# The fourth tile's norm passes behind the products of the normalised o, and 1 - f on ScalarE

## The chip, the cores and the metric

One Trainium2 chip, all 8 cores of it. Each core runs the same program on its own share: 4 of the 32 prompt sequences (2048 positions each) and 2 of the 16 sample sequences (16 positions each). Nothing is exchanged between cores. The metric is the device time in microseconds of the slowest core.

## What is computed

The reference is one layer and a final norm, on a prompt and on a short sample (cut to what matters here):

```
mod = silu(c) @ w_ada + b_ada;  shift, scale, gate = split(mod, 3)
h = rmsnorm(x, norm_g) * (1 + scale) + shift            # D = 1024
u, v, ga, qb, fb, ib, gb = split(h @ w_in)              # 7 x 512 columns
v = layernorm(v, ln_v_g, ln_v_b)
sp = masked w_sp @ v (chunks of 128 positions) + b_sp
a_out = u * sp * silu(ga)
f = lb + (1 - lb) * sigmoid(fb);  k = 1 - f;  log_f = log(f)
b = cumsum(log_f) in blocks
q_dec = silu(qb) * exp(b);  k_inv = k * exp(-b)
o = masked(q_dec k_inv^T) i + q_dec S;   S = exp(b_last) * S + k_end^T i
b_out = rmsnorm(o, gnorm_g) * silu(gb)
x = x + gate * (concat(a_out, b_out) @ w_out)
y = rmsnorm(x, g_final) * (1 + scale_f) + shift_f
```

Outputs are y, the states S and the normalised v of the sample. The lower bound lb comes from a softmax of lb_logits; f is formed as C0 + C1 * tanh(fb / 2), with C0 and C1 (and NC1 = -C1) as columns of one value per partition, so k = 1 - f is C1 + NC1 * tanh(fb / 2).

## The kernel before

**Groups and turns.** A core's 8192 prompt rows are worked in 16 groups of 512 rows (numbers 0 to 15, four tiles of 128 rows each); group 16 holds the sample rows in a single tile of 64 rows. One call of `pe_iter`, `act_iter`, `dve_iter` and `pool_iter` is one turn, with the number `it` of its group g. A turn works on three or four groups at once: the input projection and the u, v and f parts of group g; the state, attention and output projection of p = g - 1; the final norm and output of q = g - 2; and the first norm of group g + 1, whose tiles are then turned into HT by DMA transposes for the next turn. After turn 15 a tail finishes groups 15 and 16. Weights are cast to bf16 in turns 0 and 1 (`dve_cast_w`, `pool_cast_w`, `dve_cast_f`), and w_out is multiplied by the gate of a sequence into WOG in turn 1 and again in turns 5, 9 and 13 (`dve_wout`).

**Order.** Each engine has its program written out by hand and runs it in that order. Engines wait for each other by semaphores, one for each kind of step; `at(g, h)` is the value after step h of group g.

**The first norm.** Each tile t of group g + 1 is loaded into XU, ScalarE sums its squares (`act_sq`), GpSimd makes the inverse root (`pool_rstd`, tiles 0 to 2 together and tile 3 by itself, between its second and third output add `pool_y`), and VectorE makes two passes over 128 x 1024 elements: `dve_xm` (line 954, times RSTD and the row GB) and `dve_h` (line 962, plus the row SHB, to bf16). Then `sp_ht` transposes the tile into HT. In most turns the passes of tiles 0 to 2 lie among the state updates `dve_st`, and those of tile 3 follow the last of the output products `dve_fin` (line 1006) and stand ahead of the first u product. In turns 5, 9 and 13, called late, the XU tiles hold w_out first, and all four pairs of passes lie further behind. No tile but tile 0 exists in group 16, so turn 15 has no passes for tiles 1 to 3.

**The part around the change.** For each of four channel groups VectorE multiplies u with the gate (`dve_u`, line 1056) and makes the v norm product of the mixed v into SPb (`dve_sp`, line 1068, in the KI tile); GpSimd multiplies both into MIXA (`pool_mixa`). For each of four heads h of group g ScalarE makes log f (`act_ln`, line 695), VectorE the running sum (`dve_scan`, line 1082) and k = 1 - f in place in TH (`dve_kk`, line 1090), ScalarE the exponentials (`act_e`, lines 702 and 703), GpSimd KI and QD (`pool_kq`, lines 1375 and 1377). For group p, TensorE makes o (`pe_o`), ScalarE squares it (`act_osq`, line 720), TensorE takes the mean square by a matmul with a constant (`pe_ms`), in two pairs, heads 0 and 1 and heads 2 and 3; ScalarE makes the inverse root (`act_rl`, `act_re`, lines 730 and 736), and VectorE the product (`dve_rn`, lines 1099 and 1100) into MIXB. Then come the output matmuls (`pe_out`) and the residual adds (`dve_xr`, line 1120).

**Banks.** TensorE has eight result banks. `take` hands them out in a ring and lets TensorE wait until the bank's last reader is done. The first bank for a mean square is the one that the first u matmul used eight takes earlier, so it waits for `dve_u(g, 0)`; the third one waits for `dve_u(g, 3)`. The second and third output bank wait for `dve_rn(p, 2)` and `dve_rn(p, 3)`, and the next turn's v matmuls for the first four residual adds.

**SyncE** issues nearly all DMAs, in one order: in a turn the KT transpose of group p (which waits for all of its KI), the loads of the next XU tiles (or of w_out and the gate in late turns), outputs, residual inputs, and then the HT transposes of group g + 1 (each waits for its tile's `dve_h`).

The part of `dve_iter` in question is this, in the kernel before:

```
        dve_fin(dve, q, 3)
        if not late:
            dve_xm(dve, g + 1, 3)
            dve_h(dve, g + 1, 3)
        dve_modr(dve, it, 2)
        dve_vf(dve, g)
        dve_cast_w(dve, it, 5)
        dve_u(dve, g, 0)
        dve_sp(dve, g, 0)
```

## Time and profile before

| what | value |
|---|---|
| runs timed | 1464.7, 1467.02, 1577.45 us |
| median of these | 1467.02 us |
| profiled execution's own time | 1464.38 us |
| its span, slowest core (core 1) | 1462.7 us |
| spans of all cores | 1452.9 to 1462.7 us |
| TensorE matmuls busy | 1243.2 us (85%) |
| VectorE busy | 1061.4 us (73%) |
| GpSimd busy | 760.1 us (52%) |
| ScalarE busy | 695.5 us (48%) |
| chain that ended last: TensorE, VectorE | 52%, 21% |
| mean granted TensorE clock, core 1 | 0.920 |

The busy times are sums over the span; the chain of work that ended last is followed back from the last instruction, and its shares say on which engine it ran. The granted clock is a share of full speed: 1 is 2.4 GHz, one half is 1.2 GHz. The profile shows only execution on the slowest core. In its rows PE is TensorE, DVE VectorE, ACT ScalarE, POOL GpSimd, SPq SyncE's queue, and L954 is line 954 of the kernel. The engines' names for operations are those of the profile; bank numbers and some other numbers are left out of its names.

### The profile page before, as it was taken

Reading aid. Unit: us, or ns where it says so; the run is one execution under the profiler, and the core shown is the slowest. Engines: PE = TensorE matmul, PEld = TensorE weight load, DVE = VectorE, ACT = ScalarE, POOL = GpSimd, SP = SyncE. Lnnn points to the kernel's source line nnn. Section 1 sums busy time; section 2 is a strip of 40 time slices with the busy share of each in tenths; the row PEclk is TensorE's granted clock in tenths of the full one; section 3 lists DMA queues with packets and bytes.
Section 4 is the critical chain, followed back from the end, with each engine's and each line's share of the span. In section 5 each row is a group of like instructions: output and inputs, shape, how many; then the busy total and the mean of one; then the engine's idle time right before and its main releaser. Section 6 shows DMA issues by size and latency. Waiting matters only on the chain.

```text
span 1462.7 us, 21478 instructions; the slowest of 8 cores (1452.9 to 1462.7 us)
## 1 busy us (share of the span) xinstructions
PE 1243.2 (85%) x6786; PEld 572.2 (39%) x6786; DVE 1061.4 (73%) x1527; ACT 695.5 (48%) x1193; POOL 760.1 (52%) x565
## 2 busy tenths in 40 slices
...
GB/s 290 217 286 122 174 187 226 84 131 108 130 87 136 132 200 120 83 147 85 155 47 128 211 152 80 144 101 127 77 137 173 159 130 130 62 115 31 106 171 78
DMA packets 157729, 199.63 MB, mean 136 GB/s; under 512 B 107306, under 2 KB 111402, under 8 KB 156596
## 3 DMA queue, kind: packets, MB, share of 16 engines
...
q8 instruction: 59, 0.97, 0.3%
...
## 4 chain that ended last, share of the span: by engine, by line
PE 52%; DVE 21%; DMA 9%; issue 9%; POOL 5%; ACT 2%; SPq 1%; DVEq 0%; ACTq 0%; POOLq 0%
PE bank L271 52%; DVE XU L954 5%; DVE X L1006 3%; DMA WOG<-w_ada 2%; POOL X L1324 2%; DVE E L1082 2%; DVE ST L1048 1%; DVE SG L1056 1%; DVE KI L1068 1%; DVE MIXB L1100 1%; DMA X<-w_in 1%; DVE KT L1099 1%; POOL RSTD L1295 1%; DVE ATT L1017 1%; DVE XU L962 1%
## 5 line engine op out<-in xcount | busy, mean ns | idle before, releaser
L271 PE MATMUL bank<-HT,Win 128*128 128x512 bf16 (+1 forms) x2720 | 624.9, 381 | 35.4 <-DVE SG L1056 11.1
L271 PEld LDWEIGHTS bank<-HT,Win 128*128 128x128 bf16 x2720 | 249.2, 101 | 324.0 <-issue 72.4
L271 PE MATMUL bank<-Win,HT 128*128 128x512 bf16 (+1 forms) x1040 | 251.9, 398 | 19.2 <-DMA HT<-XU 16.2
L1343 POOL TENSOR_TENSOR SBF<-ST,DEC 128x512 bf16<-128x512 f32 x124 | 183.0, 1478 | 61.3 <-DVE ST L1048 55.2
L1324 POOL TENSOR_TENSOR X<-X,SHF 128x1024 f32<-128x1024 f32 x64 | 165.9, 2602 | 77.8 <-DVE X L1006 77.8
L1048 DVE SCALAR_TENSOR_TENSOR ST<-ST,DEC,bank 128x128 f32<-128x128 f32 x496 | 138.7, 340 | 72.0 <-PE bank L271 69.8
L1364 POOL TENSOR_TENSOR MIXA<-SG,KI 128x512 bf16<-128x512 f32 (+1 forms) x68 | 104.3, 1537 | 135.3 <-DVE KI L1068 135.3
L271 PEld LDWEIGHTS bank<-Win,HT 128*128 128x128 bf16 (+1 forms) x1040 | 104.8, 102 | 145.6 <-issue 43.1
L271 PE MATMUL bank<-WOG,MIXA 128*128 128x512 bf16 x512 | 129.7, 392 | 20.7 <-DVE WOG L996 15.6
L1375 POOL TENSOR_TENSOR KI<-TH,EI 128x512 bf16<-128x512 f32 (+1 forms) x68 | 92.0, 1353 | 89.7 <-ACT EI L702 85.5
L954 DVE SCALAR_TENSOR_TENSOR XU<-XU,RSTD,GB 128x1024 f32<-128x1024 f32 x64 | 112.6, 1759 | 20.6 <-POOL RSTD L1295 14.7
L271 PE MATMUL bank<-WOG,MIXB 128*128 128x512 bf16 x512 | 127.2, 387 | 0.0
L1006 DVE SCALAR_TENSOR_TENSOR X<-X,RST,GF 128x1024 f32<-128x1024 f32 x64 | 120.0, 1895 | 5.2 <-POOL RST L1433 4.2
L1120 DVE TENSOR_TENSOR X<-bank,X 128x512 f32<-128x512 f32 x128 | 84.7, 685 | 42.3 <-PE bank L271 39.6
L1082 DVE TENSOR_TENSOR_SCAN E<-BM,EI 128x512 f32<-128x512 bf16 x64 | 98.5, 1539 | 16.7 <-ACT EI L695 16.7
L962 DVE TENSOR_TENSOR XU<-XU,SHB 128x1024 bf16<-128x1024 f32 x64 | 107.9, 1686 | 1.4
L637 ACT ACTIVATE TH<-bank 128x512 f32<-128x512 f32 (+1 forms) x68 | 39.0, 583 | 113.4 <-PE bank L271 113.3
L1377 POOL TENSOR_TENSOR QD<-Q,E 128x512 bf16<-128x512 f32 (+1 forms) x68 | 91.1, 1340 | 0.0
L702 ACT ACTIVATE EI<-E 128x512 f32<-128x512 f32 (+1 forms) x68 | 41.2, 606 | 104.7 <-DVE E L1082 104.6
L653 ACT ACTIVATE SGB<-bank 128x512 bf16<-128x512 f32 (+1 forms) x68 | 39.1, 575 | 97.6 <-PE bank L271 97.5
L271 PEld LDWEIGHTS bank<-WOG,MIXA 128*128 128x128 bf16 x512 | 50.6, 100 | 85.8 <-issue 32.1
L1302 POOL TENSOR_SCALAR LNV<-MV 128x4 f32<-128x4 f32 (+1 forms) x17 | 3.3, 193 | 151.7 <-DVE MV L972 151.7
...
## 6 DMA issues: line engine op xcount, KB each, us to landing
...
```

The source lines that it names most:

```text
L271: return nc.tensor.matmul(out, lhsT, rhs, start=start, stop=True, skip_group_check=True)
L954: nc.vector.scalar_tensor_tensor(v, v, RSTD[:TS, t:t + 1], two(GB[:TS, :]), ALU.mult, ALU.mult)._wait_ge(s_rstd.sem, s_rstd.at(g, t // 3)) ...
L962: nc.vector.tensor_tensor(two(hx(t)[:TS]), xu(g, t)[:TS], two(SHB[:TS, :]), ALU.add)._wait_ge(s_xm.sem, s_xm.at(g, t)).then_inc(s_h.sem, 1)
L1006: nc.vector.scalar_tensor_tensor(xr(q, t), xr(q, t), RST2[:TS, t:t + 1], GFS if GR[q].smp else GF[:], ALU.mult, ALU.mult)._wait_ge(s_rst2. ...
L1048: i = nc.vector.scalar_tensor_tensor(ST[n % 2][:, h, :], S[:, h, :], dec[:, h:h + 1], b[:, h, :], ALU.mult, ALU.add)
L1082: nc.vector.tensor_tensor_scan(E[:, j, 0:T], (BMS if c.smp else BM)[:, 0:T], EI[:, j, 0:T], 0.0, ALU.mult, ALU.add)._wait_ge(s_ln.sem, s_l ...
L1120: nc.vector.tensor_tensor(xh, b[:TS, 0:512], xh, ALU.add)._wait_ge(s_out.sem, s_out.at(p, i)).then_inc(s_xr.sem, 1)
L1324: nc.gpsimd.tensor_tensor(xr(q, t), xr(q, t), SHFS if GR[q].smp else SHF[:], ALU.add)._wait_ge(s_fin.sem, s_fin.at(q, t)).then_inc(s_y.sem, 1)
L1343: nc.gpsimd.tensor_tensor(SBF[:, n, :, :], S[:], dec.unsqueeze(2).broadcast_to([128, 4, 128]), ALU.mult).then_inc(s_sbf.sem, 1)
L1364: nc.gpsimd.tensor_tensor(MIXA[:, g % 2, cg, 0:T], SG[:, cg, 0:T], SPb[:, cg % 2, GR[g].so:GR[g].so + T], ALU.mult)._wait_ge(s_spb.sem, s_ ...
L1375: nc.gpsimd.tensor_tensor(KI[:, h, 0:T], TH[:, h, 0:T], EI[:, j, 0:T], ALU.mult)._wait_ge(s_ei.sem, s_ei.at(g, h)).then_inc(s_ki.sem, 1)
L1377: nc.gpsimd.tensor_tensor(QD[:, h, 0:T], Q[:, h, 0:T], E[:, j, 0:T], ALU.mult)._wait_ge(s_ee.sem, s_ee.at(g, h)).then_inc(s_qd.sem, 1)
```

## The change

Three things are changed.

- In turns that are not late, VectorE's two passes of tile 3 of group g + 1 move from ahead of the first u product to behind `dve_rn(p, 3)` (and the w_out products, which only turn 1 has there), ahead of the third scan.
- In late turns the passes of tile 0, which stood ahead of `dve_rn(p, 0)`, and of tile 1 now stand together behind `dve_sp(g, 3)`; those of tiles 2 and 3 stay.
- k = 1 - f is made by ScalarE's identity activation with a scale and a bias per partition (`act_kk`), two right behind each pair of logarithms; `dve_kk` is gone. GpSimd's wait for k is as before.

```
+    def act_kk(act, g, h):
...
+        nc.scalar.activation(TH[:, h, 0:T], TH[:, h, 0:T], AF.Identity, bias=C1[:, h:h + 1], scale=NC1[:, h:h + 1])._wait_ge(
+            s_ln.sem, s_ln.at(g, h)).then_inc(s_kk.sem, 1)
@@ act_iter
         act_ln(act, g, 0)
         act_ln(act, g, 1)
+        act_kk(act, g, 0)
+        act_kk(act, g, 1)
         act_osq(act, p, 0)
         act_osq(act, p, 1)
...
         act_ln(act, g, 2)
         act_ln(act, g, 3)
+        act_kk(act, g, 2)
+        act_kk(act, g, 3)
         act_e(act, g, 2)
@@ dve_iter
         dve_fin(dve, q, 3)
-        if not late:
-            dve_xm(dve, g + 1, 3)
-            dve_h(dve, g + 1, 3)
         dve_modr(dve, it, 2)
...
         dve_sp(dve, g, 2)
-        if late:
-            dve_xm(dve, g + 1, 0)
-            dve_h(dve, g + 1, 0)
         dve_rn(dve, p, 0)
         dve_rn(dve, p, 1)
-        dve_kk(dve, g, 0)
         dve_u(dve, g, 3)
         dve_sp(dve, g, 3)
         if late:
-            dve_xm(dve, g + 1, 1)
-            dve_h(dve, g + 1, 1)
-        dve_kk(dve, g, 1)
+            for t in (0, 1):
+                dve_xm(dve, g + 1, t)
+                dve_h(dve, g + 1, t)
         dve_rn(dve, p, 2)
         dve_rn(dve, p, 3)
         for k in range(8):
             dve_wout(dve, 0 if it == 1 else -1, k)
-        if late:
-            dve_xm(dve, g + 1, 2)
-            dve_h(dve, g + 1, 2)
+        dve_xm(dve, g + 1, 2 if late else 3)
+        dve_h(dve, g + 1, 2 if late else 3)
         dve_scan(dve, g, 2)
-        dve_kk(dve, g, 2)
         for i in range(4):
             dve_xr(dve, p, i)
...
         dve_scan(dve, g, 3)
-        dve_kk(dve, g, 3)
```

The tail has the same exchange of `dve_kk` for `act_kk`, on tiles of 64 columns.

**First place: VectorE, a turn that is not late, from the last products of the attention mask and of the final norm (ATT, X<-X,RST2,GF) to the second u product.** XU<-XU,RSTD,GB and XU<-XU,SHB are the two passes of a tile (the form 2x512 is tile 3's first), SG<-bank,SG is a u product, KI<-bank,PAR,CG a v norm product and E<-BM,EI a scan. Before:

```order
L1017 TENSOR_TENSOR ATT<-bank5,MKP 128x512
L1017 TENSOR_TENSOR ATT<-bank7,MKP 128x512
L1006 SCALAR_TENSOR_TENSOR X<-X,RST2,GF 128x1024 x2
L954 SCALAR_TENSOR_TENSOR XU<-XU,RSTD,GB 128x2x512
L962 TENSOR_TENSOR XU<-XU,SHB 128x1024
L1056 TENSOR_TENSOR SG<-bank4,SG 128x512
L1068 SCALAR_TENSOR_TENSOR KI<-bank5,PAR,CG 128x512
L1082 SCALAR_TENSOR_TENSOR E<-BM,EI 128x512
L1056 TENSOR_TENSOR SG<-bank6,SG 128x512
```

After:

```order
L1033 TENSOR_TENSOR ATT<-bank5,MKP 128x512
L1033 TENSOR_TENSOR ATT<-bank7,MKP 128x512
L1022 SCALAR_TENSOR_TENSOR X<-X,RST2,GF 128x1024 x2
L1072 TENSOR_TENSOR SG<-bank4,SG 128x512
L1084 SCALAR_TENSOR_TENSOR KI<-bank5,PAR,CG 128x512
L1098 SCALAR_TENSOR_TENSOR E<-BM,EI 128x512
L1072 TENSOR_TENSOR SG<-bank6,SG 128x512
```

The two passes between the final norm's products and the first u product are gone; all else stands as it was.

**Second place: VectorE, the same turn, from the third product of the normalised o (KT<-bank,KT and MIXB<-KT,PAR,SGB) to the third residual add (X<-bank,X).** TH<-TH,NC1,C1 is 1 - f. Before:

```order
L1090 TENSOR_SCALAR TH<-TH,NC1,C1 128x512
L1099 TENSOR_TENSOR KT<-bank3,KT 128x512
L1100 SCALAR_TENSOR_TENSOR MIXB<-KT,PAR,SGB 128x512
L1099 TENSOR_TENSOR KT<-bank4,KT 128x512
L1100 SCALAR_TENSOR_TENSOR MIXB<-KT,PAR,SGB 128x512
L1082 SCALAR_TENSOR_TENSOR E<-BM,EI 128x512
L1090 TENSOR_SCALAR TH<-TH,NC1,C1 128x512
L1120 TENSOR_TENSOR X<-bank2,X 128x512
L1120 TENSOR_TENSOR X<-bank3,X 128x512
L1120 TENSOR_TENSOR X<-bank4,X 128x512
```

After:

```order
L1107 TENSOR_TENSOR KT<-bank3,KT 128x512
L1108 SCALAR_TENSOR_TENSOR MIXB<-KT,PAR,SGB 128x512
L1107 TENSOR_TENSOR KT<-bank4,KT 128x512
L1108 SCALAR_TENSOR_TENSOR MIXB<-KT,PAR,SGB 128x512
L970 SCALAR_TENSOR_TENSOR XU<-XU,RSTD,GB 128x2x512
L978 TENSOR_TENSOR XU<-XU,SHB 128x1024
L1098 SCALAR_TENSOR_TENSOR E<-BM,EI 128x512
L1128 TENSOR_TENSOR X<-bank2,X 128x512
L1128 TENSOR_TENSOR X<-bank3,X 128x512
L1128 TENSOR_TENSOR X<-bank4,X 128x512
```

Both 1 - f operations of these rows are gone, and the two passes of tile 3 stand between the last MIXB product and the scan.

**Third place: ScalarE, the same turn, from the second gate (SG<-bank) to the first logarithms of the mean square (KT<-bank,EPSC).** EI<-TH,C0,C1 is log f, JUNK<-bank the square of o. Before:

```order
L661 ACTIVATE SG<-bank7 128x512
L661 ACTIVATE SG<-bank0 128x512
L661 ACTIVATE SG<-bank1 128x512
L695 ACTIVATE EI<-TH,C0,C1 128x512 x2
L720 ACTIVATE JUNK<-bank6 128x512
L720 ACTIVATE JUNK<-bank7 128x512
L730 ACTIVATE KT<-bank2,EPSC 128x512
L730 ACTIVATE KT<-bank3,EPSC 128x512
```

After:

```order
L661 ACTIVATE SG<-bank7 128x512
L661 ACTIVATE SG<-bank0 128x512
L661 ACTIVATE SG<-bank1 128x512
L695 ACTIVATE EI<-TH,C0,C1 128x512 x2
L702 ACTIVATE TH<-TH,C1,NC1 128x512 x2
L728 ACTIVATE JUNK<-bank6 128x512
L728 ACTIVATE JUNK<-bank7 128x512
L738 ACTIVATE KT<-bank2,EPSC 128x512
L738 ACTIVATE KT<-bank3,EPSC 128x512
```

Two identity activations (TH<-TH,C1,NC1) stand between the logarithms of f and the squares; the matmul of the mean square waits for the squares.

## Rows read from the trace of the kernel before

**Rows 1.** Windows: length; PE, PEld, DVE, ACT, POOL busy; clock; DMA share; GB/s.

```profile
263.45:1263.31 999.86, 947.43 (x5253) 439.98 (x5252) 818.64 (x1172) 529.36 (x911) 598.53 (x419) 0.97 0.44 125
495.87:572.07 76.20, 72.15 (x406) 33.59 (x405) 64.15 (x89) 36.40 (x63) 44.66 (x30) 0.98 0.57 172
725.63:802.99 77.36, 73.52 (x407) 34.10 (x405) 61.87 (x89) 40.94 (x71) 47.16 (x33) 0.96 0.40 105
1263.31:1334.25 70.94, 70.52 (x406) 33.21 (x404) 49.93 (x83) 35.90 (x61) 41.40 (x31) 1.00 0.28 79
774.40:785.00 10.60, 9.50 (x54) 4.37 (x55) 10.53 (x14) 5.55 (x11) 4.66 (x3) 0.68 0.73 232
```

**Rows 2.** Timeline (start, length, us), TensorE: first v matmuls, groups 15 and 16.

```profile
1263.31 7.07 PE L271 MATMUL bank<-Win,HT 128*128 128x512 bf16 x32
...
1334.25 1.91 PE L271 MATMUL bank<-Win,HT 128*64 128x512 bf16 x8
```

**Rows 3.** Timeline, group 8, around the first u product.

```profile
762.86 3.59 DVE L1006 SCALAR_TENSOR_TENSOR X<-X,RST,GF 128x1024 f32<-128x1024 f32 x2
...
766.46 0.39 PE L271 MATMUL bank<-WMT,VH 128*128 128x128 bf16 x4
...
766.85 1.52 ACT L695 ACTIVATE EI<-TH,C 128x512 f32<-128x512 f32 x2
766.90 3.37 DVE L954 SCALAR_TENSOR_TENSOR XU<-XU,RSTD,GB 128x1024 f32<-128x1024 f32 x1 [0.45 <-POOL RSTD L1295]
...
769.29 1.08 ACT L720 ACTIVATE JUNK<-bank 128x512 bf16<-128x512 f32 x2 [0.93 <-PE bank L271]
...
770.31 3.25 DVE L962 TENSOR_TENSOR XU<-XU,SHB 128x1024 bf16<-128x1024 f32 x1
...
774.41 1.24 PE L271 MATMUL bank<-JUNK,ONESM 128*128 128x512 bf16 x2 [2.75 <-DVE SG L1056]
```

**Rows 4.** Timeline, group 15, TensorE: the two mean-square pairs.

```profile
1308.97 0.59 PE L271 MATMUL bank<-JUNK,ONESM 128*128 128x512 bf16 x2
...
1316.05 0.38 PE L271 MATMUL bank<-JUNK,ONESM 128*128 128x512 bf16 x1 [0.17 <-issue]
```

**Rows 5.** Timeline, group 5: first u product, second mean-square pair, tile 2's passes.

```profile
536.69 0.69 DVE L1056 TENSOR_TENSOR SG<-bank,SG 128x512 f32<-128x512 f32 x1 [2.59 <-PE bank L271]
...
552.34 1.24 PE L271 MATMUL bank<-JUNK,ONESM 128*128 128x512 bf16 x2 [3.90 <-DVE SG L1056]
...
560.84 2.28 DVE L954 SCALAR_TENSOR_TENSOR XU<-XU,RSTD,GB 128x1024 f32<-128x1024 f32 x1
...
563.15 1.22 DVE L962 TENSOR_TENSOR XU<-XU,SHB 128x1024 bf16<-128x1024 f32 x1
```

**Rows 6.** Timeline, group 4, TensorE: the third output bank.

```profile
483.78 1.89 PE L271 MATMUL bank<-WOG,MIXA 128*128 128x512 bf16 x8 [0.62 <-DVE KT L1099]
```

**Rows 7.** Instructions by line: VectorE's 1 - f, ScalarE's line 736, its table loads.

```profile
L1090 DVE TENSOR_SCALAR TH<-TH,NC,C 128x512 f32<-128x512 f32 (+1 forms) x68 | 40.4, 595 | 0.0
...
L736 ACT ACTIVATE KT<-KT 128x512 f32<-128x512 f32 (+1 forms) x68 | 37.6, 608 | 0.0
...
L695 ACT ACT_TABLE_LOAD x17 | 21.8, 1283 | 0.3
```

**Rows 8.** Timeline, groups 7 and 8: KT transpose and its first reader.

```profile
723.26 1.89 SPq L1549 DMA_TRANSPOSE KT<-KI  x1
...
736.30 0.39 PE L271 MATMUL bank<-IB,KT 64*128 64x128 bf16 x4
```

**Rows 9.** Timeline, group 0: weight cast, tile 3's first pass, first u matmuls.

```profile
109.77 1.90 POOL L1384 CAST Win<-WOG 128x2048 bf16<-128x2048 f32 x1
109.86 2.89 DVE L954 SCALAR_TENSOR_TENSOR XU<-XU,RSTD,GB 128x1024 f32<-128x1024 f32 x1 [8.43 <-POOL RSTD L1295]
...
115.40 3.51 PE L271 MATMUL bank<-HT,Win 128*128 128x512 bf16 x8 [5.02 <-DVE Win L918]
```

**Rows 10.** Timeline, group 1, TensorE: first output matmuls.

```profile
247.35 5.91 PE L271 MATMUL bank<-WOG,MIXA 128*128 128x512 bf16 x16 [15.56 <-DVE WOG L996]
```

43 lines of the change are left out of this document (19 added, 24 removed).

## The prediction

> **What bounds the kernel now.** I read the windows first, turn by turn, because the program repeats one turn per group of 512 rows. Thirteen turns, those of groups 2 to 14, fill 999.86 us, in which TensorE is busy for 947.43 us at a mean clock of 0.97 [rows 1]. So TensorE is the bound, but it does not run without gaps: the turn of group 8 takes 77.36 us with 73.52 us of TensorE work. The turn of group 15 has the same matmuls (406 against 407 records) and takes 70.94 us with 70.52 us busy at a clock of 1.00; its edges are the first matmul groups of two turns [rows 2]. Group 15 is the last full one, and the group behind it has only one tile, so its turn has no norm passes for a fourth tile at all. That makes it a control that is already in the trace.
>
> Next the timeline around TensorE's gap in group 8; its releaser is VectorE's product of u with the SiLU gate (line 1056, the u product below). VectorE ends the last output product of group 6 at about 766.45 (762.86 + 3.59); TensorE ends the first u matmuls at 766.46, so u could be multiplied at once. But the first pass of the next group's fourth tile stands ahead and takes 3.37 us, the second takes 3.25 us, and only at about 773.5 does u begin. The mean-square matmul needs the bank that u holds and starts at 774.41 after 2.75 us idle [rows 3]. After it the clock is down: the stretch from 774.4 to 785.0 has a granted clock of 0.68 [rows 1], a mix of the two levels 1.2 and 2.4 GHz. So a turn pays twice, for the wait and for slow matmuls after it.
>
> **Normal turns (groups 2, 3, 4, 6, 7, 8, 10, 11, 12, 14: ten).** The change takes the two passes from ahead of u. Late turns (5, 9, 13) are not among these; I take each of them at 76.20 us as group 5 has it [rows 1], so the ten take 999.86 - 3 x 76.20 = 771.3, or 77.1 us each. Without the passes I expect the control's 70.94 us plus a little. In the control the two pairs of mean-square matmuls begin at 1308.97 and 1316.05, the second pair with only 0.17 us idle [rows 4], where the first pair of group 8 stood still for 2.75 us. The little: GpSimd's pair of tiny operations for the fourth tile still stands among its output adds, so its MIXA products, which hand back the two buffers of the v part, come later than in the control. Its price lies between 0 and the 2.75 us that the old wait was [rows 3]; I take 0.3, near the control's 0.17, since each buffer is reused only two products later. Result 71.2 us, a gain of 5.9 us in each of ten turns: 59.0 us.
>
> **Where the passes go.** They stand now behind the fourth product of the normalised o (line 1100) and ahead of the third scan. Late turns have two such passes in exactly this place: 2.28 and 1.22 us [rows 5], 3.5 us together. The bounds are twice 1.2 and twice 3.3 us, the latter from the old place [rows 3]; I take 3.5, as it is measured in the new place. Behind them wait the scan, four residual adds, the last scan, and through these the last KI product, its transpose KT and everything behind it in SyncE's queue. Two 1 - f operations leave this stretch (0.6 us each, [rows 7]), so the KT transpose is issued about 3.5 - 1.2 = 2.3 us later against the matmuls. Before, it is issued at 723.26 and first used at 736.30, 13.0 us later [rows 8]; the loads of x behind it are read later still. That hides 2.3 us, so I count nothing. The fourth tile's HT transpose, which the passes now also make later, is needed only by the fourth v matmul group: in the control v starts 18.2 us after the second mean-square pair (1334.25 - 1316.05), and three groups of v take another 5.3 us (24/32 of 7.07, [rows 2]). The residual adds free banks that the next v matmuls take, also later than the adds can end. Uncovered, each microsecond would cost ten.
>
> The length of a pass varies by its place: 3.37 and 3.25 us in the old one [rows 3], 2.28 and 1.22 in the new one [rows 5]. The Trainium skill, GPSIMD Engine Reference, section 1 (Specifications), says that the two engines contend for SBUF interfaces when VectorE has two SBUF inputs; GpSimd is at its KI and QD products there, so by that rule alone both passes would keep the long form. The rows show one long and one short. By the rule the shift would be 6.6 - 1.2 = 5.4 us instead of 2.3, still under 13.0, and the sum the same.
>
> **1 - f on ScalarE.** VectorE loses 68 operations of 595 ns, 40.4 us in all [rows 7]. None of it is on the path of TensorE in normal turns beyond what is counted: the control still has its 1 - f operations, and only 0.17 us of waiting is left there. ScalarE gains 68. The operation has a bias and a scale per partition, as line 695 has, whose pair took 1.52 us [rows 3]; the nearest row without both is line 736 at 608 ns [rows 7]. I take 0.76 each. Two of them stand now ahead of the squares of o (line 720), which sat idle for 0.93 us before they began at 769.29 [rows 3]. So the squares move by about 1.52 - 0.93 = 0.6 us and end near 771.0, while TensorE, without the stall, wants them at about 771.5 (group 8's first mean-square matmul less its 2.75 us idle is 771.66). Hidden, by half a microsecond; without that cover 0.6 us in each turn. The second pair stands ahead of the third and fourth exponentials and delays KI by at most 1.5 us, under the same 13.0.
>
> The Trainium skill, ScalarE: Activation LUTs, section "Table sets: the hidden batching unit", says that identity is in every table set. No row here shows it right behind a logarithm, so the trace neither agrees nor disagrees; by it no table load is added and the term stays 0.
>
> **Late turns (5, 9, 13).** Their stall is 3.90 us at the second mean-square pair [rows 5], and u of the fourth channel group now comes before the passes of tiles 0 and 1. That stall goes. But the third and fourth products of the normalised o now stand behind four passes in one row, and the third output bank waits for the fourth of them: group 4 shows this wait, 0.62 us [rows 6]. Those products come earlier only by the two 1 - f operations ahead of them, 2 x 0.6 = 1.2 us. So the wait changes its place and 1.2 us is won in each, 3.6 in all; bounds 0 and 5.3 (76.20 - 70.94) each. Against that the w_out and gate loads of a late turn stand behind KT in the queue and arrive some 2.3 us later. VectorE idles 2.59 us before u there [rows 5], which absorbs most; I take 0.6 each, 1.8 lost.
>
> **First turn (group 0).** VectorE's first pass of the fourth tile starts only at 109.86, and behind it stands the cast of the u weights; TensorE begins u at 115.40 after 5.02 us idle. GpSimd casts the other half from 109.77, for 1.90 us, so u could begin at about 111.8 [rows 9]. Gain 3.6 us; bounds 0 and 3.7. What follows there waits for the same casts, so the gain stays. In the second turn TensorE stands 15.56 us for the w_out products [rows 10], which wait for their loads; the passes stand behind them and ahead of residual adds that wait for TensorE anyway: 0.
>
> **The sum.** 59.0 + 3.6 + 3.6 - 1.8 = 64.4 us. The profiled execution took 1464.38 us (span 1462.7 and 1.7 around it); that gives 1400.0 us. The median of the runs shown is 1467.02, 2.6 us higher, and its lowest 1464.7, so I leave the sum at the profiled execution. The floor is TensorE without gaps: 999.86 - 13 x 70.52 = 83.1, plus 3.6, gives 1377.7.
>
> **Rivals.**
> 1. *The stall comes back one buffer later.* The fourth u product stands behind the first two normalised products, and those behind ScalarE's squares, now 0.6 us later. For it: the control shows 0.17 us idle there, so there is no reserve. Against: in the control VectorE also did a 1 - f operation ahead of u, which now goes. If half of the wait and of the slow clock returns, 3 us in each of ten turns: 1400.0 + 30 = 1430.
> 2. *ScalarE reloads a table* for the identity, as it does at line 695 for 1.28 us [rows 7]. A switch there and back puts 2.6 us ahead of the squares, 2 us of it uncovered, and the clock falls again, 3.9 us a turn: in 10 normal, 3 late and the last turn 54 us, leaving about 1454. Against: squares, copies, logarithms and exponentials share this stretch without a load in the trace.
> 3. *Slower.* SyncE's queue is in order: it now stands at the fourth tile's HT transpose until the late passes end, and KT, the weight loads and the x loads stand behind it. From a shift of about 10 us (13.0 less a transpose's landing) the state matmuls wait for KT, or VectorE's first passes for x, in every turn. If loads come 9 us after they are wanted, ten turns lose 9.0 - 5.9 each: 1464.4 - 5.4 + 31 = 1490. For it: the queue has one order and one late step holds up all behind it. Against: the shift I find is 2.3, with the long passes 5.4.
>
> **How the numbers follow.** Forecast 0.84, rival 1 0.10, rival 2 0.03, rival 3 0.03. About 2% (29 us) is what a measurement of this kernel can tell from no change, so the border of faster is 1438. The forecast and nearly all of rival 1 lie under it: faster 0.93; rival 2 and what is left of rival 1: same 0.04; slower 0.03. The range runs from 1384, where most of the 0.3 and the late turns' stalls go too, to 1424, where three eighths of the gain are lost.
>
> **What would show it.** Right: normal turns of about 71 us with a clock near 1.00; waits for the u product near zero; late turns near 75; ScalarE's new operation 0.76 us and no new table loads; KT issued 2 to 3 us later against TensorE. Wrong: a wait for u or for ScalarE's squares at a mean-square matmul, a wait for KT or HT at a turn's start, or a clock under 0.9 without a gap.

## The result

The changed kernel takes 1405.39 us (median of 4 runs, 1403.53 to 1544.61) against 1467.75 us (median of 4, 1464.7 to 1577.45) for the kernel before: a ratio of 0.9584, with a 95% interval of 0.956 to 0.9608. Faster by about 62 us; 1400.0 had been forecast. Runs in which a die had a lower clock, one of each kernel here, stay in the medians, here and below, and are left out of every ratio.

The profiled execution has its own time of 1403.85 us and a span of 1402.2 us (core 3; the spans of the others go down to 1392.6). First its windows in the order of [rows 1]: turns 2 to 14, group 5 (late), group 8, group 15, the stretch behind the second mean-square pair of group 8, and the output matmuls of group 5.

```profile
257.44:1204.90 947.46, 923.88 (x5254) 433.96 (x5253) 773.37 (x1120) 563.12 (x960) 609.45 (x419) 0.99 0.44 131
472.37:549.88 77.51, 73.52 (x406) 33.80 (x404) 65.33 (x88) 40.99 (x70) 47.38 (x31) 0.96 0.57 174
692.68:764.82 72.14, 70.50 (x406) 33.19 (x405) 58.02 (x85) 43.70 (x75) 47.86 (x34) 1.00 0.42 114
1204.90:1275.37 70.47, 70.35 (x405) 33.21 (x403) 47.55 (x79) 40.69 (x69) 41.68 (x32) 1.00 0.31 84
746.60:757.20 10.60, 10.24 (x47) 4.69 (x48) 8.59 (x8) 6.56 (x11) 8.13 (x5) 1.00 0.79 177
534.16:546.00 11.84, 11.84 (x43) 4.64 (x44) 9.74 (x11) 5.34 (x9) 4.87 (x6) 0.76 0.85 200
```

The turn of group 8 went from 77.15 us at a clock of 0.96 to 72.14 at 1.00. (It starts at 725.84 in the kernel before; the window of [rows 1] begins 0.2 us too early and gives 77.36.) The turn of group 5 became longer, not shorter: 77.51 us at 0.96, where it was 76.20 at 0.98.

The timeline of group 8, the answer to [rows 3] (start, length, engine and instruction, idle before it and its releaser):

```profile
729.69 3.58 DVE L1022 SCALAR_TENSOR_TENSOR X<-X,RST,GF 128x1024 f32<-128x1024 f32 x2
...
733.50 0.69 DVE L1072 TENSOR_TENSOR SG<-bank,SG 128x512 f32<-128x512 f32 x1 [0.23 <-PE bank L271]
...
738.33 0.59 PE L271 MATMUL bank<-JUNK,ONESM 128*128 128x512 bf16 x2
...
746.68 0.38 PE L271 MATMUL bank<-JUNK,ONESM 128*128 128x512 bf16 x1 [1.36 <-DVE SG L1072]
...
747.34 0.38 PE L271 MATMUL bank<-JUNK,ONESM 128*128 128x512 bf16 x1 [0.28 <-DVE KI L1084]
...
752.08 2.29 DVE L970 SCALAR_TENSOR_TENSOR XU<-XU,RSTD,GB 128x1024 f32<-128x1024 f32 x1
754.40 2.18 DVE L978 TENSOR_TENSOR XU<-XU,SHB 128x1024 bf16<-128x1024 f32 x1
```

VectorE now waits for TensorE ahead of the first u product (0.23 us) and not the other way round, and the first mean-square pair starts with no idle time, where it had 2.75 us. What is left is 1.36 and 0.28 us at the second pair. The passes in their new place take 2.29 and 2.18 us.

ScalarE's new operation and its neighbours in the same turn, then by line over the span, with the table loads of that line:

```profile
733.68 1.52 ACT L695 ACTIVATE EI<-TH,C 128x512 f32<-128x512 f32 x2
735.11 1.51 ACT L702 ACTIVATE TH<-TH,C,NC 128x512 f32<-128x512 f32 x2
736.52 1.06 ACT L728 ACTIVATE JUNK<-bank 128x512 bf16<-128x512 f32 x2
```

```profile
L702 ACT ACTIVATE TH<-TH,C,NC 128x512 f32<-128x512 f32 (+1 forms) x68 | 49.6, 777 | 0.0
...
L695 ACT ACT_TABLE_LOAD x17 | 21.8, 1283 | 0.3
```

They take 777 ns on the mean, four of the 68 being on 64 columns, and two in a row 1.51 us. No load lies in between: 17 loads before and 17 after. The squares run straight behind, with no idle time, and end at 737.6, ahead of the mean-square pair at 738.33.

The late turn of group 5, VectorE and TensorE, beside [rows 5]:

```profile
525.52 1.28 DVE L970 SCALAR_TENSOR_TENSOR XU<-XU,RSTD,GB 128x1024 f32<-128x1024 f32 x1
526.83 2.18 DVE L978 TENSOR_TENSOR XU<-XU,SHB 128x1024 bf16<-128x1024 f32 x1
528.93 2.28 DVE L970 SCALAR_TENSOR_TENSOR XU<-XU,RSTD,GB 128x1024 f32<-128x1024 f32 x1
531.25 2.17 DVE L978 TENSOR_TENSOR XU<-XU,SHB 128x1024 bf16<-128x1024 f32 x1
533.34 0.68 DVE L1107 TENSOR_TENSOR KT<-bank,KT 128x512 f32<-128x512 f32 x1
```

```profile
529.52 1.03 PE L271 MATMUL bank<-WOG,MIXA 128*128 128x512 bf16 x4
534.16 5.28 PE L271 MATMUL bank<-WOG,MIXA 128*128 128x512 bf16 x12 [3.62 <-DVE KT L1107]
539.23 3.90 PE L271 MATMUL bank<-WOG,MIXB 128*128 128x512 bf16 x16
```

The four passes stand in one block from 525.52 to 533.4. TensorE reaches the output matmuls earlier than before and waits there 3.62 us for the third normalised product, at the second output bank.

### A table over all cores

The slowest core is not the same one in every run. So I took from each trace, on every core, the start of the first v matmul of each turn, and averaged over the eight cores. "Start" is where turn 2 starts; "normal" is the mean of turns 2, 3, 4, 7, 8, 11 and 12, "late" of 5, 9 and 13, "next" of 6, 10 and 14, the normal turns right behind a late one. Six versions have the same code ahead of turn 2 (the changed kernel, e3, e4, e10, e12, e13), and their starts lie between 254.2 and 257.1; their normal turns agree within 0.1 us. The normal turns are of two kinds: in the changed kernel those of groups 4, 8 and 12, each ahead of a late turn, take 72.1 us on the mean and the other seven 71.4.

| kernel | time, us | ratio to before (95%) | start | normal | late | next | late + next |
|---|---|---|---|---|---|---|---|
| before | 1467.75 | 1 | 260.7 | 77.14 | 76.14 | 77.43 | 153.56 |
| changed | 1405.39 | 0.9584 (0.956 to 0.9608) | 254.2 | 71.72 | 77.11 | 71.40 | 148.52 |
| e1_move_only | 1418.88 | 0.9704 (0.9661 to 0.9746) | 256.3 | 72.31 | 78.25 | 71.86 | 150.11 |
| e2_kk_only | 1468.88 | 0.9951 (0.9934 to 0.9968) | 261.0 | 76.69 | 75.52 | 77.49 | 153.01 |
| e3_late_old | 1404.93 | 0.9586 (0.9568 to 0.9604) | 256.4 | 71.72 | 75.42 | 72.30 | 147.71 |
| e4_late_split | 1408.02 | 0.9608 (0.9589 to 0.9627) | 256.2 | 71.73 | 74.48 | 74.62 | 149.10 |
| e5_rstd | 1407.99 | 0.9602 (0.9588 to 0.9616) | 254.0 | 71.88 | 77.39 | 72.08 | 149.47 |
| e7_first_pass_ahead | 1428.99 | 0.9748 (0.973 to 0.9766) | 258.2 | 73.90 | 76.87 | 73.60 | 150.46 |
| e9_tile3_behind_last_scan | 1410.5 | 0.9607 (0.9588 to 0.9626) | 258.0 | 71.75 | 77.79 | 71.41 | 149.20 |
| e10_late_chain | 1413.89 | 0.9624 (0.9589 to 0.9659) | 255.7 | 71.77 | 76.39 | 73.75 | 150.14 |
| e11_chain_rstd | 1415.67 | 0.9648 (0.963 to 0.9665) | 254.4 | 71.86 | 76.91 | 74.09 | 151.00 |
| e12_late_square | 1409.17 | 0.9606 (0.9577 to 0.9634) | 256.8 | 71.81 | 77.38 | 71.41 | 148.78 |
| e13_split_square | 1410.1 | 0.9596 (0.9565 to 0.9626) | 257.1 | 71.72 | 74.44 | 72.93 | 147.37 |
| e14_start_old | 1408.87 | 0.9609 (0.9589 to 0.963) | 260.5 | 71.77 | 76.84 | 71.40 | 148.24 |

From the first two rows: ten normal turns give 7 x 5.42 + 3 x 6.03 = 56.0 us, the late turns lose 3 x 0.97 = 2.9, the start gives 6.5, turn 15 (70.94 to 70.47) 0.5. The mean span fell from 1458.1 to 1396.3, 61.8 us; the 1.7 that are left lie in the tail.

### The profile page after: what moved, and what is told of

The parts are those of the page before. It is cut to its first block, busy times and chain, and to the rows that moved or that the text cites. A ratio compares the mean times of both kernels' runs of the same rounds, so it can differ in the third digit from the quotient of the medians.

```text
span 1402.2 us, 21478 instructions; the slowest of 8 cores (1392.6 to 1402.2 us)
## 1 busy us (share of the span) xinstructions
PE 1215.7 (87%) x6786; PEld 564.8 (40%) x6786; DVE 1006.7 (72%) x1459; ACT 740.9 (53%) x1261; POOL 770.2 (55%) x565
## 4 chain that ended last, share of the span: by engine, by line
PE 67%; DVE 13%; DMA 8%; issue 6%; POOL 3%; ACT 2%; SPq 1%; DVEq 0%; ACTq 0%; POOLq 0%
PE bank L271 67%; DMA WOG<-w_ada 2%; DVE MIXB L1108 2%; DVE KI L1084 2%; DVE KT L1107 2%; DVE XU L978 1%; DVE XU L970 1%; DVE SG L1072 1%; DMA X<-w_adaf 1%; DVE E L1098 1%; DMA XU<-xp 1%; DMA Win<-w_out 1%; POOL MIXA L1359 1%; DMA HT<-XU 1%; DMA spo<-ST 1%
## 5 line engine op out<-in xcount | busy, mean ns | idle before, releaser
L271 PE MATMUL bank<-HT,Win 128*128 128x512 bf16 (+1 forms) x2720 | 607.6, 373 | 19.1 <-DVE WOG L954 8.6
L271 PE MATMUL bank<-Win,HT 128*128 128x512 bf16 (+1 forms) x1040 | 241.2, 386 | 23.5 <-DMA HT<-XU 20.4
L1319 POOL TENSOR_TENSOR X<-X,SHF 128x1024 f32<-128x1024 f32 x64 | 165.4, 2596 | 77.9 <-DVE X L1022 77.9
L271 PE MATMUL bank<-WOG,MIXA 128*128 128x512 bf16 x512 | 135.9, 406 | 29.4 <-DVE WOG L1012 15.2
L271 PEld LDWEIGHTS bank<-Win,HT 128*128 128x128 bf16 (+1 forms) x1040 | 101.5, 99 | 141.4 <-issue 33.4
L1359 POOL TENSOR_TENSOR MIXA<-SG,KI 128x512 bf16<-128x512 f32 (+1 forms) x68 | 100.4, 1492 | 71.2 <-DVE KI L1084 71.2
L1098 DVE TENSOR_TENSOR_SCAN E<-BM,EI 128x512 f32<-128x512 bf16 x64 | 101.6, 1589 | 12.5 <-ACT EI L695 12.5
L1372 POOL TENSOR_TENSOR QD<-Q,E 128x512 bf16<-128x512 f32 (+1 forms) x68 | 105.3, 1548 | 0.0
L970 DVE SCALAR_TENSOR_TENSOR XU<-XU,RSTD,GB 128x1024 f32<-128x1024 f32 x64 | 99.4, 1553 | 8.1 <-DMA SHB<-modscr 6.9
L978 DVE TENSOR_TENSOR XU<-XU,SHB 128x1024 bf16<-128x1024 f32 x64 | 100.9, 1576 | 1.4
L645 ACT ACTIVATE Q<-bank 128x512 f32<-128x512 f32 (+1 forms) x68 | 39.1, 575 | 88.1 <-PE bank L271 87.7
```

Source lines behind the costliest of these rows:

```text
L271: return nc.tensor.matmul(out, lhsT, rhs, start=start, stop=True, skip_group_check=True)
L970: nc.vector.scalar_tensor_tensor(v, v, RSTD[:TS, t:t + 1], two(GB[:TS, :]), ALU.mult, ALU.mult)._wait_ge(s_rstd.sem, s_rstd.at(g, t // 3)) ...
L978: nc.vector.tensor_tensor(two(hx(t)[:TS]), xu(g, t)[:TS], two(SHB[:TS, :]), ALU.add)._wait_ge(s_xm.sem, s_xm.at(g, t)).then_inc(s_h.sem, 1)
L1098: nc.vector.tensor_tensor_scan(E[:, j, 0:T], (BMS if c.smp else BM)[:, 0:T], EI[:, j, 0:T], 0.0, ALU.mult, ALU.add)._wait_ge(s_ln.sem, s_l ...
L1319: nc.gpsimd.tensor_tensor(xr(q, t), xr(q, t), SHFS if GR[q].smp else SHF[:], ALU.add)._wait_ge(s_fin.sem, s_fin.at(q, t)).then_inc(s_y.sem, 1)
L1359: nc.gpsimd.tensor_tensor(MIXA[:, g % 2, cg, 0:T], SG[:, cg, 0:T], SPb[:, cg % 2, GR[g].so:GR[g].so + T], ALU.mult)._wait_ge(s_spb.sem, s_ ...
```

## The experiments

### Which part carries the gain

```
@@ e1_move_only, against the changed kernel
-        act_kk(act, g, 0)
-        act_kk(act, g, 1)
...
         dve_rn(dve, p, 1)
+        dve_kk(dve, g, 0)
         dve_u(dve, g, 3)
...
@@ e2_kk_only, against the kernel before
+        act_kk(act, g, 0)
+        act_kk(act, g, 1)
...
         dve_rn(dve, p, 1)
-        dve_kk(dve, g, 0)
         dve_u(dve, g, 3)
...
```

> The changed kernel with 1 - f back on VectorE, in the places that it has in the kernel before; the passes stay in their new places. Theory (VectorE's path from the v products to the last column sums of v is the bound in a normal turn, so the two 1 - f instructions that stand in or ahead of it, 0.6 us each, cost up to 0.6 us in each of ten normal turns, and 1.2 us in each of three late turns through the second output bank): 6 to 10 us above the changed kernel, about 1413 us. Rival (the passes alone carry the gain, 1 - f lies in slack wherever it stands): the changed kernel's time within 2 us.

> The kernel before with 1 - f on ScalarE and no pass moved. Theory (the wait at the first mean-square pair, made by the two passes ahead of u, is the larger part): normal turns 76.3 to 77.1 us, 0 to 10 us below the kernel before, about 1460 us. Rival (the engine change carries the gain, the moved passes only shift the wait): below 1435 us, with normal turns near 73 us. What e1 and e2 each gain is then to be held against the gain of the whole, 62 us: a sum well below it would mean that the parts need each other.

Measured: the passes alone have a ratio of 0.9704 to before, 1 - f alone 0.9951, both 0.9584. Against 1467 us these are gains of 43, 7 and 61 us, and the two singles add up to 50: the parts need each other. In a normal turn 1 - f on VectorE costs some 0.46 us (71.86 against 71.40, in group 8 72.58 against 72.14), as expected, and in group 8 it is TensorE's wait at the second mean-square pair that grows, from 1.36 us to this (core 1):

```profile
752.70 0.38 PE L271 MATMUL bank<-JUNK,ONESM 128*128 128x512 bf16 x1 [1.81 <-DVE SG L1056]
```

The late turns account for 1.1 us each, and single normal turns of some cores were 2 us longer in e1 (74.3 instead of 72.6). Over turns 2 to 15 e1 is 9.4 us longer than the changed kernel, in the theory's range of 6 to 10. The time missed that range: the medians differ by 13.5 us and the two ratios by 17 us, with intervals of 6 and 4 us either way. The mean spans of the two profiled executions differ by 12.0 us, of which 2.1 lie in the start of turn 2; the rest of the time's difference stays open. In e2 the normal turns stayed at 76.9 us on the mean of the ten, so its rival falls, and its gain of 7 us by the ratio is within the theory's 0 to 10.

### How far time ahead of u counts

```
@@ e7_first_pass_ahead
         dve_fin(dve, q, 3)
+        if not late:
+            dve_xm(dve, g + 1, 3)
...
-        dve_xm(dve, g + 1, 2 if late else 3)
+        if late:
+            dve_xm(dve, g + 1, 2)
         dve_h(dve, g + 1, 2 if late else 3)
```

> The changed kernel with the first of tile 3's two passes back ahead of the v norm products, the second stays behind them. Theory (VectorE time ahead of u delays the first mean-square pair one for one above the slack of 1 to 2 us, and the pass takes 2.3 to 3.4 us there): normal turns 73 to 75 us, 15 to 35 us above the changed kernel, 1420 to 1440 us. Rival (only the two passes together exceed a slack of some 5 us, so that one of them alone is free): within 3 us of the changed kernel.

Measured 1428.99 us, as the theory had it. Seven normal turns take 73.6 us (71.4 in the changed kernel), that of group 8 74.3 (72.1). The timeline of group 8 in this run:

```profile
748.84 3.38 DVE L970 SCALAR_TENSOR_TENSOR XU<-XU,RSTD,GB 128x1024 f32<-128x1024 f32 x1 [0.45 <-POOL RSTD L1293]
...
752.14 0.68 DVE L1072 TENSOR_TENSOR SG<-bank,SG 128x512 f32<-128x512 f32 x1
...
753.45 0.66 PE L271 MATMUL bank<-JUNK,ONESM 128*128 128x512 bf16 x2
756.24 1.89 PE L271 MATMUL bank<-HT,Win 128*128 128x512 bf16 x8 [2.14 <-DVE SG L1072]
```

One pass of 3.38 us ahead of u puts 2.14 us of waiting into TensorE at the bank behind the mean-square pair, and the turn is 2.2 us longer. The pair itself, which the theory named, is not late: it starts 45.66 us into the turn here (753.45 - 707.79) and 45.65 in the changed kernel. The remaining 1.2 us of the pass are slack. Both passes ahead of u cost 5.3 us a turn (e2 against the changed kernel, ten turns), more than twice as much as one. The clock is a part of it: behind the wait in e7 it stayed at 1.00 (the window below), behind the 2.75 us of the kernel before it was 0.68 [rows 1].

```profile
756.00:766.00 10.00, 8.38 (x60) 4.18 (x61) 8.31 (x11) 6.56 (x14) 4.46 (x5) 1.00 0.80 262
```

### The wait that is left, and the queue

```
@@ e5_rstd, GpSimd
         pool_y(pool, q, 1)
-        if not late:
-            pool_rstd(pool, g + 1, 1)
...
         pool_mixa(pool, g, 2)
+        if not late:
+            pool_rstd(pool, g + 1, 1)
         pool_mixa(pool, g, 3)
@@ e9_tile3_behind_last_scan, VectorE
-        dve_xm(dve, g + 1, 2 if late else 3)
-        dve_h(dve, g + 1, 2 if late else 3)
+        if late:
+            dve_xm(dve, g + 1, 2)
+            dve_h(dve, g + 1, 2)
...
         dve_scan(dve, g, 3)
+        if not late:
+            dve_xm(dve, g + 1, 3)
+            dve_h(dve, g + 1, 3)
         for i in range(4, 8):
```

> The changed kernel; in the turns that are not late, GpSimd's 1/rms pair for tile 3 stands behind three of the four products for MIXA instead of between the output adds. Theory (in a normal turn the last wait of TensorE, 1.36 us at the second mean-square pair, comes from GpSimd, whose MIXA products start late because of that pair, 1.05 + 1.48 us): the wait falls below 0.5 us, normal turns 70.5 us instead of 71.4, 8 to 10 us below the changed kernel in all, about 1396 us. Rival (the wait is set by VectorE's own sequence): normal turns stay at 71.4 us, within 2 us. Second rival (the pair in its new place gives tile 3's passes late and the transposes with them): a wait for the transposed H at the start of a turn, no gain or a loss.

> The changed kernel; in the turns that are not late, tile 3's passes stand one scan and four residual adds later than the change puts them, behind the fourth scan and ahead of the last four adds. It tests the prediction's rival of SyncE's in-order queue: that the transpose of K and the next tiles' loads, which stand behind tile 3's transpose on it, decide once that transpose is late. Theory (the transpose of K is issued 2.3 us later than before in the changed kernel, out of 13 us of slack, and 4 to 6 us more still fit): normal turns 71.4 to 72.5 us, 0 to 8 us above the changed kernel. Rival (the queue or the last adds are already at their limit): normal turns above 74 us, 25 us or more above the changed kernel, with a wait for the transposed H or K in them.

e5 missed in the time, 1407.99 us, and shows two kinds of turn. Those of groups 4, 8 and 12 became 0.5 us shorter (71.6 instead of 72.1), the other seven 0.7 us longer (72.1 instead of 71.4). First group 8, VectorE's third v norm product and GpSimd's first products for MIXA in the changed kernel, then in e5 (core 5) those products and TensorE's wait; the turns start at 692.68 and 695.62:

```profile
739.23 4.65 POOL L1359 TENSOR_TENSOR MIXA<-SG,KI 128x512 bf16<-128x512 f32 x3
741.52 0.75 DVE L1084 SCALAR_TENSOR_TENSOR KI<-bank,PAR,CG 128x512 f32<-128x512 f32 x1 [1.18 <-POOL MIXA L1359]
```

```profile
741.65 4.65 POOL L1359 TENSOR_TENSOR MIXA<-SG,KI 128x512 bf16<-128x512 f32 x3
749.10 0.38 PE L271 MATMUL bank<-JUNK,ONESM 128*128 128x512 bf16 x1 [0.91 <-DVE SG L1072]
```

The products for MIXA start 46.55 us into the turn in the one and 46.03 in the other. In the changed kernel VectorE waits 1.18 us for them; in e5 that wait is gone, and TensorE's wait falls from 1.36 to 0.91 us. So in these three turns GpSimd's pair does set a part of the wait, as the theory had it. Now group 7, VectorE's first scan, its fourth u product and TensorE's wait, in the changed kernel (start 621.28) and in e5 (start 623.54):

```profile
663.37 1.61 DVE L1098 TENSOR_TENSOR_SCAN E<-BM,EI 128x512 f32<-128x512 bf16 x1
673.61 0.68 DVE L1072 TENSOR_TENSOR SG<-bank,SG 128x512 f32<-128x512 f32 x1
674.55 0.38 PE L271 MATMUL bank<-JUNK,ONESM 128*128 128x512 bf16 x1 [0.69 <-DVE SG L1072]
```

```profile
665.63 3.40 DVE L1098 TENSOR_TENSOR_SCAN E<-BM,EI 128x512 f32<-128x512 bf16 x1
676.55 0.68 DVE L1072 TENSOR_TENSOR SG<-bank,SG 128x512 f32<-128x512 f32 x1
677.49 0.38 PE L271 MATMUL bank<-JUNK,ONESM 128*128 128x512 bf16 x1 [1.09 <-DVE SG L1072]
```

There VectorE does not wait for MIXA, and the pace is VectorE's, as the first rival had it. With GpSimd's operations at other times the same scan takes 3.40 us instead of 1.61, and the fourth u product begins 53.01 us into the turn instead of 52.33. Those 0.7 us are the turn's. Why the scan takes longer isn't shown. By the table that is 7 x 0.16 + 3 x 0.68 = 3.2 us lost over the ten turns, near the 2.6 of the two times.

e9 held: 1410.5 us, with normal turns of 71.4 to 72.1 us as in the changed kernel. The queue in that run, and the passes:

```profile
766.70 1.26 DVE L970 SCALAR_TENSOR_TENSOR XU<-XU,RSTD,GB 128x1024 f32<-128x1024 f32 x1
767.99 2.18 DVE L978 TENSOR_TENSOR XU<-XU,SHB 128x1024 bf16<-128x1024 f32 x1
```

```profile
758.15 13.64 SPq L1535 DMA_TRANSPOSE HT<-XU  x4
771.96 2.46 SPq L1548 DMA_TRANSPOSE KT<-KI  x1
```

The next turn starts at 771.66: KT is issued 0.3 us behind that start. In the changed kernel (start 764.82) it is 0.7 ahead, in this row:

```profile
764.14 1.99 SPq L1544 DMA_TRANSPOSE KT<-KI  x1
```

Before it was 2.6 ahead (723.26 [rows 8] against a start of 725.84). So the change moved it by 1.9 us, and another 1.0 did not lengthen a normal turn. In the changed kernel the HT transposes ahead of it in the queue are done with at 758.36 and KT waits for GpSimd's last KI, which ends at 764.06; in e9 the last KI ends at 769.09 and KT stands behind the HT transposes until 771.79. So in e9 it is the queue's order that holds KT, 2.9 us later in all than in the kernel before. The late turns take 77.8 us on the mean instead of 77.1, where single cores of the changed kernel range from 76.0 to 77.9. The 4 to 6 us more that the theory named were not tried, and the limit was not reached.

### The late turns

```
@@ e3_late_old
         dve_sp(dve, g, 2)
+        if late:
+            dve_xm(dve, g + 1, 0)
+            dve_h(dve, g + 1, 0)
         dve_rn(dve, p, 0)
...
         if late:
-            for t in (0, 1):
-                dve_xm(dve, g + 1, t)
-                dve_h(dve, g + 1, t)
+            dve_xm(dve, g + 1, 1)
+            dve_h(dve, g + 1, 1)
         dve_rn(dve, p, 2)
@@ e4_late_split
         if late:
-            for t in (0, 1):
-                dve_xm(dve, g + 1, t)
-                dve_h(dve, g + 1, t)
+            dve_xm(dve, g + 1, 0)
+            dve_h(dve, g + 1, 0)
         dve_rn(dve, p, 2)
         dve_rn(dve, p, 3)
+        if late:
+            dve_xm(dve, g + 1, 1)
+            dve_h(dve, g + 1, 1)
```

> The changed kernel, with the late turns' passes in the order of the kernel before (tile 0 ahead of the first pair of rn, tile 1 ahead of the second). The late turns took 77.5 us with the passes of tiles 0 and 1 in one block. Theory (the block of four passes, 7.9 us, holds up the second rn pair and with it the second output bank, and the fallen clock stretches what follows): late turns about 75 us, 6 to 8 us below the changed kernel in all, if one pair of passes ahead of each rn pair holds up either by less. Rival (what a late turn costs comes from the loads of w_out and of the residual rows on the queue, and not from the order of the passes): late turns stay at 77 to 78 us, the time of the changed kernel within 2 us. Second rival: the first mean-square pair waits again and the late turns are longer than 77.5 us.

> The changed kernel, where in the late turns the second pair of rn stands between the passes of tile 0 and those of tile 1. Theory (the second output bank waits for that pair, so taking 4.4 us of passes from ahead of it takes away its wait of 3.6 us and the fall of the clock behind it): late turns 72 to 73.5 us, 12 to 16 us below the changed kernel in all, about 1391 us. Rival (the loads on the queue set the late turn's length): within 2 us of the changed kernel. Second rival (the block of passes only moves on and holds up the next scan and the kv products): late turns 75 to 76.5 us, 3 to 7 us below.

Both miss in the time, 1404.93 and 1408.02 us. e3 hits in the late turn, 75.4 us; e4's 74.5 lies above its theory's 73.5 and below the second rival's 75. The turn behind gives back 0.9 and 3.2 us. e3 has the old order in late turns and can't be told from the changed kernel, so that part of the change brings nothing. In e4 the wait at the second output bank is gone, and this has come in its place at the start of the next turn (core 4):

```profile
542.38 12.38 SPq L1533 DMA_TRANSPOSE HT<-XU  x4
...
551.28 8.46 PE L271 MATMUL bank<-Win,HT 128*128 128x512 bf16 x32 [4.10 <-DMA HT<-XU]
```

The v matmuls take 8.46 us where they take 7.07 at full clock. The chain behind it is read in the code and the trace: tile 3's load needs halves of the buffers of tiles 0 and 1, so it waits for the second pass of tile 1; then follow ScalarE's square, GpSimd's root, the passes and the transpose. e4 issued the load at 540.37, 66.2 us into the turn; the changed kernel at 533.50, 61.1 us into it. Four runs try to shorten that chain; e13_split_square is e4 with e12, e11_chain_rstd is e10 with e5:

```
@@ e12_late_square, ScalarE
-        if late:
-            act_sq(act, g + 1, 3)
         act_ln(act, g, 2)
...
         act_kk(act, g, 3)
+        if late:
+            act_sq(act, g + 1, 3)
@@ e10_late_chain, VectorE, with e4 and e12
         dve_scan(dve, g, 2)
+        if late:
+            dve_xm(dve, g + 1, 3)
+            dve_h(dve, g + 1, 3)
         for i in range(4):
             dve_xr(dve, p, i)
-        if late:
-            dve_xm(dve, g + 1, 3)
-            dve_h(dve, g + 1, 3)
```

> The run e4_late_split with two more moves, in late turns alone: ScalarE's square for tile 3 behind the third and fourth Ln and 1 - f, and VectorE's passes of tile 3 ahead of the first four residual adds. In e4 the first mean-square wait and the wait for the second output bank were gone, but the next turn waited 2.7 to 4.1 us for the transposed H of tiles that came late, and the turn behind it was 2 to 3 us longer. Theory (a late turn has two chains that share VectorE: the output banks, and the loads, square, passes and transposes of tile 3; ScalarE's square ahead of the Ln holds up the scan by 2.0 to 3.5 us, and the four adds of 2.46 us stand ahead of the passes): tile 3's passes 4 to 6 us earlier, late turns 72 to 73.5 us with 71.4 to 72.4 behind them, 10 to 15 us below the changed kernel, about 1393 us. Rival (the first transposes, behind tile 0's passes and the two broadcast loads on the queue, set the start of the next turn, not tile 3): 0 to 4 us below the changed kernel.

> e5 and e10 together. Theory (they act in different turns, so their gains add): 8 to 10 us from normal turns and 10 to 15 us from late ones, about 1383 us. Rival (what e5 or e10 gain is given back by the other's turns): no better than the better of the two.

> The changed kernel; in late turns ScalarE's square for tile 3 stands behind the third and fourth Ln and 1 - f instead of ahead of them. In the changed kernel VectorE idles 2.0 us there ahead of the third scan. Theory (TensorE is busy without a wait from the second output bank to the end of a late turn, so VectorE's idle time lies in slack): late turns stay at 76 to 78 us, within 2 us of the changed kernel. Rival (the scan, the adds and tile 3's passes behind it set the start of the next turn): late turns 1.5 to 2 us shorter, 5 us below in all.

> The run e4_late_split with only the square's move of e12 (tile 3's passes stay behind the first four residual adds, which in e10 waited for them and held up TensorE's output banks for 17.9 us in 4 waits). Theory (VectorE's 3.5 us of idle time ahead of the third scan is what made the residual adds and tile 3's transposed H late in e4): the waits for the transposed H fall from 2.7 to 4.1 us to under 1 us, late turns 72 to 73.5 us, the turns behind them 72 to 73, 8 to 12 us below the changed kernel. Rival (what is taken from the passes ahead of the second rn pair always returns as a wait for late tiles, because VectorE's whole work between the last tile's load and the next turn is the bound): late turn and the one behind it together stay at 148 to 149 us, within 3 us of the changed kernel.

e12: late turns 77.38 us, as expected of slack; its time, 1409.17 us, is 3.8 above the changed kernel's instead of within 2, with ratios whose intervals overlap. e10 and e11 miss, 1413.89 and 1415.67 us: with the passes ahead of the adds, the next v matmuls wait for a bank of an add:

```profile
556.13 9.00 PE L271 MATMUL bank<-Win,HT 128*128 128x512 bf16 x32 [4.96 <-DVE X L1128]
```

e13 misses too: late turns of 74.44 us instead of 72 to 73.5, and the wait for the transposed H is still 3.02 us, where under 1 was expected. It has the shortest pair of turns, 147.37 us against 148.52. Rows of core 2 show both sides: the stretch of the output matmuls, the late turn, the v matmuls behind it, and their wait.

```profile
531.67:543.51 11.84, 11.82 (x56) 5.22 (x55) 11.70 (x11) 3.88 (x6) 6.19 (x4) 1.00 0.27 66
474.19:548.84 74.65, 70.91 (x405) 33.22 (x404) 64.91 (x86) 40.91 (x69) 45.75 (x31) 1.00 0.58 177
548.84:557.36 8.52, 8.52 (x32) 3.52 (x33) 6.98 (x12) 6.08 (x12) 2.51 (x2) 0.81 0.74 137
```

```profile
548.84 8.69 PE L271 MATMUL bank<-Win,HT 128*128 128x512 bf16 x32 [3.02 <-DMA HT<-XU]
```

Three times 1.15 us is 3.5 in all, and its time, 1410.1 us with a ratio of 0.9596 (0.9565 to 0.9626), can't be told from the changed kernel's. Its rival, that what is taken from ahead of the second pair comes back as a wait for late tiles, fits better, though not fully: the pair of turns is 0.6 us below the rival's 148. No version tried can be told to beat the changed kernel.

### The start

```
@@ e14_start_old
         dve_fin(dve, q, 3)
+        if it < 2:
+            dve_xm(dve, g + 1, 3)
+            dve_h(dve, g + 1, 3)
...
+        if it > 1:
+            dve_xm(dve, g + 1, 2 if late else 3)
+            dve_h(dve, g + 1, 2 if late else 3)
```

> The changed kernel with tile 3's passes back in their old place in the first two turns only; 1 - f stays on ScalarE. The mean over the cores of the start of turn 2 was 260.7 us in the kernel before, 261.0 with 1 - f moved alone (e2_kk_only), 256.3 with the passes moved alone (e1_move_only) and 254.0 to 258.2 in the runs that have both. Theory (the passes hold up the casts of the last weights and the v products behind them in the first turn, the prediction's 3.6 us): the start of turn 2 comes back to 259 to 261 us, the time is 3 to 6 us above the changed kernel, about 1410 us, and normal turns stay at 71.4 us. Rival (the start differs by the loads' own scatter from run to run and not by the passes): 254 to 257 us.

Measured: turn 2 starts at 260.5 us, outside the 254.2 to 257.1 of the six versions that have the changed kernel's code there. The theory holds for the start; the time, 1408.87 us, is the 3 to 6 us higher that it asked for, but the intervals of the two ratios overlap. TensorE's first u matmuls in the changed kernel (core 3) and in e14 (core 5), each with the window that they fill:

```profile
110.95 1.89 PE L271 MATMUL bank<-HT,Win 128*128 128x512 bf16 x8 [0.47 <-POOL Win L1379]
```

```profile
110.95:112.84 1.89, 1.89 (x11) 0.94 (x12) 0.00 (x0) 1.86 (x3) 0.00 (x0) 1.00 0.64 234
```

```profile
114.52 3.57 PE L271 MATMUL bank<-HT,Win 128*128 128x512 bf16 x8 [4.57 <-DVE Win L934]
```

```profile
114.52:118.09 3.57, 3.57 (x10) 1.33 (x11) 0.00 (x0) 0.31 (x1) 0.00 (x0) 0.50 0.00 0
```

From the kernel before to the changed one the wait goes from 5.02 us [rows 9] to 0.47, and the eight matmuls behind it from 3.51 to 1.89. The clock in them is 1.00 in the changed kernel and 0.50 in e14, behind its wait of 4.57 us.

## Why the prediction was right, and where it was wrong

**Normal turns: right.** Forecast 71.2 us, measured 71.6 over the ten (71.4 in seven, 72.1 in groups 4, 8 and 12); 56.0 us of gain instead of 59.0. The control, turn 15, was the right row to take. The 77.36 us read for group 8 should be 77.15; no term rests on it.

**The little that was added, 0.3 us: too small, its reason right in three turns of ten.** Against the control's 70.94 us it came to 0.7 on the mean: 0.5 in seven turns and 1.2 in the other three. The remaining waits at the second pair are 0.69 + 0.28 us in group 7 and 1.36 + 0.28 in group 8. In group 8 VectorE waits 1.18 us for GpSimd's MIXA, the mechanism that the prediction priced, and e5, which takes it away, makes those turns 0.5 us shorter. In the other seven that wait is not there, and e5 makes them longer. Rival 1's mechanism, the wait one buffer later, is there in a small form.

**The passes in their new place: right that it is hidden.** They take 4.47 us instead of the 3.5 taken. By the rule of the Trainium skill (GPSIMD Engine Reference, section 1, Specifications) both would keep the long form of 3.3. The trace does not show that: the row has both above 2.1 and below 3.3, and the same pass has 1.23 us and 2.18 us in other places of this trace, so the measured row decides. KT moved by 1.9 us against the 2.3 forecast, and by e9 a shift of 2.9 us does not lengthen a normal turn; the 10 us of rival 3 were not tried.

**1 - f on ScalarE: right in its cost.** 1.51 us for two, against 1.52 taken, and no table load more. The rule of the Trainium skill (ScalarE: Activation LUTs, section "Table sets: the hidden batching unit") that identity is in every set agrees with the trace: 17 loads before and after. Rival 2 falls. That none of it lay on TensorE's path in normal turns was wrong by 0.46 us a turn (e1), and so was the argument from the control, whose own turn takes 70.94 us in e1 and 70.47 with 1 - f on ScalarE.

**Late turns: wrong, in sign.** "The wait changes its place and 1.2 us is won in each" failed: 1.0 us was lost in each on the mean. The place was one bank off (the second output bank, which waits for the third normalised product), and the price left out the clock. Up to the output matmuls the 1.2 us were won: in the changed kernel the output matmuls go on behind the wait at 61.79 us into the turn (534.16 - 472.37) with the four of the first bank already done, which is 0.87 us of work in the rows at full clock, against the first of them at 62.17 before (558.04 - 495.87). Then the clock fell. The same 11.84 us behind that point in the kernel before:

```profile
558.04:569.88 11.84, 11.78 (x55) 5.22 (x54) 9.70 (x12) 4.63 (x8) 6.24 (x7) 1.00 0.89 201
```

55 matmul records at a clock of 1.00 there, 43 at 0.76 in the changed kernel. To the next turn it is 15.72 us, and before it was 14.03 with those four matmuls in it, so 13.2 for the same work: 2.6 us lost against 1.2 won. Before, the slow stretch lay ahead of the output matmuls, in the 5.70 us from 552.34 to 558.04 (clock 0.70); now it lies in them. Moving the stall did not remove it, and e4, which takes the wait away, makes the late turn 2.6 us shorter (74.48 against 77.11). I had priced this very effect for normal turns and left it out for the late ones. The 1.8 us for late loads did not show: VectorE still waits 1.97 us for TensorE ahead of u in group 5, as it did for 2.59 us before [rows 5].

**First turn: right in kind, 3.6 forecast, 6.5 measured** in this trace and 4.6 on the mean of the six versions (256.1 against 260.7). The wait was priced well: TensorE begins u at 110.95 us, and at 114.52 in e14 with the old order, 3.6 us later, while GpSimd's cast starts at 108.69 and 108.89. What was not counted are the slow matmuls behind the wait, 3.57 us instead of 1.89. The rest of the 6.5 is scatter of the start, as the five other versions with the same code show.

So 59.0 + 3.6 + 3.6 - 1.8 = 64.4 stands against 56.0 + 6.5 - 2.9 + 0.5 + 1.7 = 61.8. The mechanism and the main term held; that the total came within 2.6 us is partly luck, since the late turns were 4.7 us worse than forecast and the start 2.9 better.
